# A hybrid decoder step: the prompt's attention heads run one step apart

## What was changed

TensorE's list in the four steps of the second mixer is reordered. Before, a step was scores of its head (from the second step on), gate, transposes, projection, values. Now it is gate, values of the head before, transposes of its head, scores of the next, projection; the values of the last head follow the last projection. The first four samples' values move from behind the second projection to behind the second gate, after the first head's values. ScalarE's and VectorE's work on an attended head moves one step later, the last head's to behind the loop.

```diff
@@ TensorE
                 for i in range(PAIRS_D):
-                    if i > 0:
-                        pe.wait_ge(p_exp, l * (NT * AH) + NT * i)
-                        prompt_scores(i)
                     gate(1, i)
                     if i == 0:
                         pe.wait_ge(s_prob, l + 1)
                         for m in range(MT):
                             r = nc.tensor.transpose(ps[:, 7, m * P:(m + 1) * P], spr[:, m * P:(m + 1) * P], ident[:, :])
                         r.then_inc(spt_psum, 1)
+                    if i == 1:
+                        pe.wait_ge(pz_ready, MT * (l + 1))
+                    if i > 0:
+                        prompt_values(i - 1)
+                    if i == 1:
+                        for b in range(BATCH):
+                            sample_values(b)
                     prompt_transposes(i)
+                    if i < PAIRS_D - 1:
+                        pe.wait_ge(p_exp, l * (NT * AH) + NT * (i + 1))
+                        prompt_scores(i + 1)
                     if i == 0:
                         pe.wait_ge(b_ready, KB * (l + 1))
                     project(1, i)
-                    if i == 0:
-                        pe.wait_ge(pz_ready, MT * (l + 1))
-                    prompt_values(i)
-                    if i % 2:
-                        for b in range(BATCH):
-                            sample_values(i // 2 * BATCH + b)
+                prompt_values(PAIRS_D - 1)
+                for b in range(BATCH, NS):
+                    sample_values(b)
@@ ScalarE
+                def attended_hi(i):
+                    act.wait_ge(pv_psum, l * AH + i + 1)
+                    s_.copy(strewn(HH, i + 2 * KB, end=TP), chunks(ps[:, 7, 0:TP])).then_inc(c_hi, 1)
+
                 for i in range(PAIRS_D):
...
                     hi(n + 3, 1)
-                    act.wait_ge(pv_psum, l * AH + i + 1)
-                    s_.copy(strewn(HH, i + 2 * KB, end=TP), chunks(ps[:, 7, 0:TP])).then_inc(c_hi, 1)
+                    if i > 0:
+                        attended_hi(i - 1)
+                attended_hi(PAIRS_D - 1)
@@ VectorE
+                def attended_lo(i):
+                    dve.wait_ge(c_hi, l * (AH + 1) + i + 1)
+                    rest(strewn(HL, i + 2 * KB, end=TP), chunks(ps[:, 7, 0:TP]), strewn(HH, i + 2 * KB, end=TP)).then_inc(c_ready, 1)
+
                 for i in range(PAIRS_D):
...
                     branch_y(1, i)
                     branch_add(1, i)
-                    dve.wait_ge(c_hi, l * (AH + 1) + i + 1)
-                    rest(strewn(HL, i + 2 * KB, end=TP), chunks(ps[:, 7, 0:TP]), strewn(HH, i + 2 * KB, end=TP)).then_inc(c_ready, 1)
+                    if i > 0:
+                        attended_lo(i - 1)
+                attended_lo(PAIRS_D - 1)
```

## What the kernel has to compute

```python
def _mixer(x, k_mem, v_mem, ...):          # 4 heads x 128, 256 memory tokens
    z = x @ w_in
    cv, cb, cc, lx, lg, q, gl = jnp.split(z, IN_OFFSETS, axis=-1)
    ...
    y_lru = (h * jax.nn.gelu(lg)) @ lru_out
    s = jnp.einsum('bthd,bmhd->bhtm', qh, k_mem).astype(jnp.float32) * (ATT_HEAD_DIM ** -0.5)
    p = jax.nn.softmax(s, axis=-1).astype(x.dtype)
    o = jnp.einsum('bhtm,bmhd->bthd', p, v_mem).reshape(bsz, t, ATT_WIDTH)
    y_att = o @ att_out
    g = jax.nn.sigmoid(gl).reshape(bsz, t, N_BRANCH, D_MODEL)
    merged = g[:, :, 0] * y_conv + g[:, :, 1] * y_lru + g[:, :, 2] * y_att
    return merged @ w_o, ...
```

## Where the time went without the edit

| | |
|---|---|
| time, median of 3 runs | 1339.38 us (1338.61 to 1340.2) |
| profiled execution | 1340.06 us, span 1338.3 us |
| TensorE matmul (PE) busy | 1328.1 us, 99% of the span |
| VectorE (DVE) busy | 900.6 us, 67% |
| ScalarE (ACT) busy | 670.8 us, 50% |
| chain that ended last | PE 97%, DVE 2%, issue 1% |
| granted TensorE clock, mean | 0.999 |
| PE's listed waits, whole run | 3.1, 0.8, 0.3, 0.2 and 0.2 us |

### Profiler output for the unedited kernel

The page is one execution under the profiler, slowest core; times in us unless marked ns, Lnnn a source line. Parts: engine busy times, 40 slices in busy tenths (PEclk is TensorE's granted clock), DMA queues, the critical chain, the costliest instruction groups (busy, mean ns, idle before and its releaser), DMA issues.

```text
span 1338.3 us, 25534 instructions
## 1 busy us (share of the span) xinstructions
PE 1328.1 (99%) x10598; PEld 1314.2 (98%) x10598; DVE 900.6 (67%) x1195; ACT 670.8 (50%) x901; POOL 40.5 (3%) x74
## 2 busy tenths in 40 slices
PE   8999999999999999999999999999999999999998
PEld 8999999999999999999999999999999999999997
DVE  5555658588865885554686556586997568755545
ACT  5444446546444674444474444465554456644433
POOL 0100000000100010000000000000001000000000
PEclk9999999999999999999999999999999999999999
DMA  7755455764756555555546554547556564655551
GB/s 250 225 174 172 142 174 162 235 218 158 268 184 192 179 190 181 172 172 167 176 162 198 174 170 140 182 160 251 174 199 225 179 194 138 199 174 174 167 174 60
DMA packets 71974, 243.70 MB, mean 182 GB/s; under 512 B 8128, under 2 KB 8144, under 8 KB 71632
## 3 DMA queue, kind: packets, MB, share of 16 engines
q1 hardware_dynamic: 65376, 219.31, 51.3%
q0 software_dynamic: 5936, 22.01, 4.5%
q10 hardware_dynamic: 576, 1.18, 0.3%
HBM read 238.97 MB, written 3.50 MB: 181 GB/s over the span
## 4 chain that ended last, share of the span: by engine, by line
PE 97%; DVE 2%; issue 1%; DMA 0%; ACT 0%; DVEq 0%; ACTq 0%
PE ps L512 31%; PE ps L513 31%; PE ps L514 31%; PE ps L756 1%; PE ps L749 1%; PE ps L741 1%; PE ps L772 1%; DMA raw<-in_ffn_wg 0%; DVE wlo L1162 0%; PE ps L544 0%; PE ps L609 0%; PE ps L545 0%; PE ps L549 0%; PE ps L763 0%; DVE tiles L1373 0%
## 5 line engine op out<-in xcount | busy, mean ns | idle before, releaser
L512 PE MATMUL ps<-tiles,whi 128*128 128x288 f32 (+2 forms) x3232 | 934.8, 289 | 0.4 <-DVE tiles L1373 0.2
L514 PE MATMUL ps<-tiles,wlo 128*128 128x288 f32 (+2 forms) x3232 | 932.8, 289 | 0.0
L513 PE MATMUL ps<-tiles,whi 128*128 128x288 f32 (+2 forms) x3232 | 930.7, 288 | 0.0
L1162 DVE TENSOR_TENSOR wlo<-raw,whi 128x1024 fp32r<-128x1024 f32 (+1 forms) x448 | 507.0, 1140 | 273.9 <-ACT whi L851 268.7
L851 ACT CAST whi<-raw 128x1024 fp32r<-128x1024 f32 (+1 forms) x446 | 436.9, 985 | 431.5 <-PE ps L514 413.2
L512 PEld LDWEIGHTS ps<-tiles,whi 128*128 128x128 f32 x3232 | 605.0, 187 | 3.1 <-issue 1.8
L513 PEld LDWEIGHTS ps<-tiles,whi 128*128 128x128 f32 x3232 | 604.9, 187 | 0.3
L514 PEld LDWEIGHTS ps<-tiles,wlo 128*128 128x128 f32 x3232 | 604.8, 187 | 0.0
L1234 DVE SCALAR_TENSOR_TENSOR pool<-pool,ps 128x576 f32<-128x576 f32 x41 | 30.9, 753 | 50.4 <-ACT pool L890 50.4
L890 ACT ACTIVATE pool<-ps 128x576 f32<-128x576 f32 x41 | 26.7, 650 | 71.7 <-PE ps L514 71.7
L1162 DVE TENSOR_TENSOR tiles<-pool,tiles 128x576 fp32r<-128x576 f32 (+4 forms) x64 | 52.2, 822 | 0.5
(11 more groups left out here) (213 smaller groups left out, 664.2 us busy)
## 6 DMA issues: line engine op xcount, KB each, us to landing
raw<-in_w_in SPq DMA_DIRECT2D x96, 512.0 KB, 4.2
raw<-in_ffn_wu SPq DMA_DIRECT2D x88, 512.0 KB, 3.9
raw<-in_ffn_wg SPq DMA_DIRECT2D x86, 512.0 KB, 3.6
raw<-in_ffn_wd SPq DMA_DIRECT2D x80, 512.0 KB, 3.7
raw<-in_w_o SPq DMA_DIRECT2D x16, 512.0 KB, 4.2
raw<-in_ffn_wd SPq DMA_DIRECT2D x16, 256.0 KB, 2.7
raw<-in_w_k_mem SPq DMA_DIRECT2D x8, 512.0 KB, 4.6
raw<-in_w_v_mem SPq DMA_DIRECT2D x8, 512.0 KB, 3.8
```

The lines of the kernel that those rows point to most:

```text
L512: mm(out, wh, mh, start=start, stop=False)
L513: mm(out, wh, ml, start=False, stop=False)
L514: return mm(out, wl, mh, start=False, stop=stop)
L1162: return v.tensor_tensor(out, full, high.bitcast(F32), sub)
```

## Timing with the edit

Slower: a run takes 0.62% more time than it did.

The kernel takes 1347.54 us (median of 6 runs, 1346.39 to 1349.75) where the kernel before took 1339.45 beside it: a ratio of 1.0062, interval 1.0052 to 1.0072, so slower by 7.0 to 9.6 us. The profiled execution took 1346.39 us, with a span of 1344.6.

What follows compares the result with a forecast made beforehand. The prediction took TensorE, busy 99% of the span, to bound the kernel: 1339.4 + 5.2 for the waits - 0.8 for merged groups = 1343.8 us, slower by 0.3%, between 1341.6 and 1346.0.

Steps and rivals of the forecast that it cites:

- Main cause: Second mixer, last head's values: TensorE waits for bank 7 until VectorE's rest of the third head, about 2.6 us a layer.
- The step that failed: End of the second mixer's stage: the two waits counted as 2.6 us in each layer, 5.2 in both.
- The regrouping: Second mixer: plain fp32 groups fall from eight to five a layer, giving back some 0.8 us in two layers.
- The prediction's own reading: Behind four lone transposes the first product holds the next back 0.22 us, pace 0.13: about 0.1, entry perhaps 0.15.
- The way to the other side: Second mixer: wait only about 1.5 us a layer, merged groups give 3 in all, leaving 1339.4; within 0.2% had chance 0.13.

Runs made afterwards that it cites:

- the second chip: The changed kernel run again with no new edit, beside the kernel with its wait filled with products: 1348.90 us, ratio 1.0074 (1.0060 to 1.0088).

## Review

### Why the prediction had the direction and the cause but not the size

**Main cause: right.** The prediction said that the last head's values, which still follow the fourth projection directly, would have to wait until VectorE has taken the rest (the low part) of the third head out of bank 7, work now moved behind other work that needs that projection, and that TensorE would stand 2.6 us in each layer. The trace shows a wait of 2.60 us in each of the two layers, ended by exactly that rest. With the last head's values put into a free bank, and nothing else altered, the wait is gone and the kernel takes 1339.26 us, 0.9997 of the kernel before (0.9988 to 1.0006). With the rest moved ahead of one 0.75 us sum on VectorE the wait is 1.93 us and the time 1345.32. So the wait, with what it draws after it, is the cause of the whole slowdown. That both figures read 2.6 is partly luck: the prediction's is from the old start of the values to the end of the rest, the trace's from the end of the last product to the new start. The values start 2.75 us later than before, and with 0.08 us more behind them a wait costs 2.83 us, 5.7 in both layers and not 5.2.

**The step that failed: a wait was priced as its own length.** The prediction counted 5.2 us for two waits of 2.6 and nothing behind them, for 1343.8 us; 1347.54 was measured, outside 1341.6 to 1346.0. What it put at nothing, without a word, is TensorE's clock. While TensorE stood, or up to about 1.3 us after it began again, the granted clock fell from 1.00 to 0.50, stayed there for over 3 us, and the 68 small matmuls behind the wait took 4.4 to 4.5 us and not 2.9. That is 1.5 to 1.6 us for each fall. It isn't met every time: one profiled execution of the changed kernel had it in the second layer alone (1346.39 us), another in both (1348.53). When 20 products that nobody reads kept TensorE busy through the wait, on the same chip, the clock stayed at 1.00 behind both waits and the median was 1345.62 us where the changed kernel had 1348.90: 3.28 us for the clock alone. The Trainium skill's page "TensorE: Matmul & The Clock Gate", under "Terms", prices time at the lower clock by the share of pulses that the gate takes out. This trace agrees: in the second layer of the changed kernel's first profiled execution four microseconds in a row were granted 0.69, 0.50, 0.50 and 0.60, which lack 0.31 + 0.50 + 0.50 + 0.40 = 1.7 us of full clock, and 1.5 us came out longer.

**The regrouping was put too high.** The prediction gave 0.8 us back for plain fp32 matmuls merged from eight groups into five in each layer. Measured, the stretch from the first mixer's last projection to the last product of the fourth projection shrank from 49.02 to 48.92 us in the first layer and from 49.04 to 48.91 in the second, 0.2 us in both. The prediction's own reading shows why: alone, four transposes held TensorE 0.35 us and delayed the next product by 0.09; between values and scores they take as much, as these two lines of the changed kernel's timeline show, 0.44 us from start to start.

```profile
384.12 0.60 PE L763 MATMUL ps<-ident,pool 128*128 128x128 f32 x4
384.56 1.03 PE L756 MATMUL ps<-kt,pool 128*128 128x256 f32 x4
```

**The sum as it was measured.** A layer pays 2.83 us from the wait and 1.5 to 1.6 when the clock falls. Two layers less 0.2 make 5.5 us without a fall, 7.0 with one, 8.7 with two, on top of 1339.45. The measured 8.1 (7.0 to 9.6) lies between one fall and two; on the second chip, where the trace shows two, 9.7 (8.0 to 11.8) was measured. Of the 3.7 us by which the prediction's 4.4 fell short, the waits' true price and the regrouping are about 1.1 together; without a fall of the clock the sum would have been 1344.9 us, inside the range.

**The way to the other side.** The prediction's strongest counter-case, no loss at all, needed a wait of only 1.5 us a layer, because VectorE comes through its list sooner, and 0.5 us from each merged group. VectorE came through no sooner: its first piece behind the fourth projection started 0.38 us after the start of the last product, as before, and the rest ended 2.73 us after it, where that place in the list had ended 2.75 after it before. The rest itself needs nothing from that projection, only its place in the list is behind it, which is why moving it ahead of one sum took 0.67 us off the wait. The merged groups gave a tenth of a microsecond in a layer.

**What stays open.** The kernel with its waits filled lost 6.3 and 6.4 us on the two chips where the waits less the regrouping account for 5.5; that is inside its intervals (4.0 to 7.6 and 4.2 to 7.8). In the first of its profiled executions the changed stretches cost 5.4 us more than in that of the kernel before, and 0.9 of the other 1.0 us lies ahead of them, where the traces differ by as much without any change there: the first mixer's last projection begins between 349.88 and 351.97 us in all but one of the seven. That this holds for the medians too isn't shown. What decides whether a given wait draws the fall of the clock was not tried.

### What to carry to other kernels

When a list is shifted by one step, look at its two ends: in the middle the buffer was free a whole gate ahead, but the last piece has no such work in front of it, and its buffer's release had moved behind work that depends on the step just finished. A second buffer for the last piece alone took the whole loss away; releasing the first buffer one place earlier in VectorE's list took 0.67 us off each wait. On an engine that is busy 99% of the time, price a new wait by its length plus what the granted clock does behind it, and read that clock in stretches of a microsecond, since the mean over the run barely shows it: 0.999 in the profiled kernel before, 0.998 with one fall, 0.997 with two.

### What the runs showed of the hardware

- Waits of 2.60 us, and of 1.93, were followed by a fall of TensorE's granted clock to 0.50 for over 3 us; in the first layer of two executions, one with either wait, it stayed at 1.00. With the 2.60 us filled with products it never fell there.
- The fall need not come inside the wait. In the execution with two falls the clock was still 1.00 when TensorE began again at 402.10, and fell at about 403, while it ran the small matmuls of the values; behind a wait of 1.93 us it fell 1.3 us after TensorE had begun again.
- Small matmuls behind the wait are not needed for it. In the first FFN of one execution TensorE stood 1.84 us, ran dense 288-column products from 23.72 us on, and the clock was 0.50 from about 25 us, with products then 0.24 us apart and not 0.13.
